# Expert stage: when its tables, its store indices and its final loads are made ready

**Trace summary.** One profiled execution on the slowest core, in us unless ns is written; L12 is line 12 of the kernel. 1 busy time (PEld: TensorE's weight loads), 2 busy tenths in 40 slices (PEclk: granted clock), 3 DMA queues, 4 the chain that ended last, 5 costly groups with the idle time before them and its releaser, 6 DMA issues.

```text
span 1194.8 us, 14559 instructions
## 1 busy us (share of the span) xinstructions
PE 1090.6 (91%) x4908; PEld 679.9 (57%) x4909; DVE 453.7 (38%) x703; ACT 286.8 (24%) x362; POOL 409.0 (34%) x382
## 2 busy tenths in 40 slices
PE   6999999999999999999999479979999977997880
PEld 4788888888788888888876323323333322332220
DVE  5999999454365235522211620100111100100005
ACT  5422232223354234423221301101111100110012
POOL 4544666455684355454451001111111101111110
PEclk8999999999999999999999679999999998999995
DMA  6122222222223132223256749999999999999955
GB/s 227 71 106 107 75 100 106 106 81 95 106 105 106 71 141 105 105 80 105 105 211 290 294 200 425 425 427 425 429 427 426 425 429 426 428 427 427 428 213 215
DMA packets 32331, 283.75 MB, mean 237 GB/s; under 512 B 6606, under 2 KB 6750, under 8 KB 12976
## 3 DMA queue, kind: packets, MB, share of 16 engines
q1 hardware_dynamic: 25856, 271.03, 55.8%
q0 software_dynamic: 6448, 12.36, 2.8%
HBM read 281.26 MB, written 13.63 MB: 247 GB/s over the span
## 4 chain that ended last, share of the span: by engine, by line
PE 72%; DMA 16%; DVE 4%; POOL 3%; issue 3%; ACT 0%; SPq 0%; POOLq 0%; DVEq 0%; ACTq 0%
PE mm L555 16%; DMA ew<-in_w 15%; PE mm L354 15%; PE mm L355 15%; PE mm L353 15%; PE mm L566 6%; POOL w_lo L860 2%; PE tr L540 1%; POOL sqv_sum L902 1%; PE st L547 1%; DMA xt<-in_xT 1%; PE st L471 1%; DVE x_tok L1398 1%; DMA got<-ys 1%; DVE hp_lo L1010 1%
## 5 line engine op out<-in xcount | busy, mean ns | idle before, releaser
L860 POOL TENSOR_TENSOR w_lo<-w_raw,w_hi 128x512 fp32r<-128x512 f32 x216 | 281.7, 1337 | 244.3 <-ACT w_hi L632 244.3
L555 PE MATMUL mm<-ew,xgT 128*64 128x512 f32 x1152 | 275.6, 623 | 42.5 <-DMA ew<-in_w 38.4
L353 PE MATMUL mm<-h_hi,w_hi 128*128 128x512 f32 x576 | 225.5, 391 | 0.0
L354 PE MATMUL mm<-h_lo,w_hi 128*128 128x512 f32 x576 | 224.3, 389 | 0.0
L355 PE MATMUL mm<-h_hi,w_lo 128*128 128x512 f32 x576 | 224.3, 389 | 0.0
L555 PEld LDWEIGHTS mm<-ew,xgT 128*64 128x64 f32 x1152 | 81.3, 142 | 208.8 <-issue 159.0
L1387 DVE TENSOR_TENSOR eup<-mm,esig 128x256 f32<-128x256 f32 x36 | 15.3, 424 | 410.5 <-ACT esig L812 410.5
L1080 DVE SCALAR_TENSOR_TENSOR tr<-zb_pad,par,tr 128x512 f32<-128x512 f32 x232 | 154.7, 739 | 0.0
L566 PE MATMUL mm<-ew,eactT 128*64 128x512 f32 x576 | 130.7, 595 | 1.0 <-ACT eactT L817 1.0
L632 ACT ACTIVATE w_hi<-w_raw 128x2048 fp32r<-128x2048 f32 x54 | 103.2, 1912 | 116.4 <-PE mm L355 109.1
L353 PEld LDWEIGHTS mm<-h_hi,w_hi 128*128 128x128 f32 x576 | 108.1, 188 | 23.4 <-issue 0.7
(11 more groups left out here) (260 smaller groups left out, 1200.2 us busy)
## 6 DMA issues: line engine op xcount, KB each, us to landing
ew<-in_w SPq DMA_DIRECT2D x96, 2048.0 KB, 29.3
w_raw<-in_stream SPq DMA_DIRECT2D x54, 1024.0 KB, 4.7
got<-ys SPq DMA_DIRECT2D x8, 512.0 KB, 7.2
w_raw<-in_stream SPq DMA_DIRECT2D x4, 512.0 KB, 8.9
xt<-in_xT SPq DMA_DIRECT2D x4, 512.0 KB, 8.4
x1T<-in_xT POOLq DMA_DIRECT2D x1, 2048.0 KB, 10.4
hs<-h SPq DMA_DIRECT2D x4, 512.0 KB, 5.2
out_dram<-x_tok SPq DMA_DIRECT2D x4, 512.0 KB, 2.6
```

The source lines that it names most:

```text
L353: nc.tensor.matmul(acc[:, :], w_hi[s][:, j, k, :], hi[:, k, :], start=(k == 0), stop=False)
L354: nc.tensor.matmul(acc[:, :], w_hi[s][:, j, k, :], lo[:, k, :], start=False, stop=False)
L555: last = nc.tensor.matmul(mm[s][0][j * SLOTS:(j + 1) * SLOTS, :], xgT[:, k, s * SLOTS:(s + 1) * SLOTS], ew13[w][:, k, j, :], start=(k == 0 ...
L860: last = TTo(w_lo[s][:, :, at_k, :], w_raw[s][:, :, at_k, :], w_hi[s][:, :, at_k, :].bitcast(F32), ALU.subtract)
```

**Old kernel.**

| what | before |
|---|---|
| median of 3 runs | 1199.71 us |
| lowest and highest run | 1198.91 and 1199.8 us |
| the profiled execution | 1196.72 us |
| its span in the trace | 1194.8 us |
| TensorE busy | 1090.6 us (91%) |
| VectorE busy | 453.7 us (38%) |
| GpSimd busy | 409.0 us (34%) |
| ScalarE busy | 286.8 us (24%) |
| items worked off | 36 (18 pairs) |

**Task.**

```python
g_idx = jnp.argmax(group_logits, axis=-1)              # one of 4 groups
top_logit, top_idx = lax.top_k(exp_logits, TOP_K)      # 2 of its 8 experts
top_w = jax.nn.softmax(top_logit, axis=-1) * g_p
expert = (g_idx[:, None] * EXPERTS_PER_GROUP + top_idx).reshape(-1)
...
def expert_block(args):
    xe, e = args
    return (jax.nn.silu(xe @ w1[e]) * (xe @ w3[e])) @ w2[e]
...
y = jax.ops.segment_sum(yb * slot_w[:, None], slot_tok, num_segments=t + 1)[:t]
...
x = x + hier_moe(rms_norm(x, norm_ffn[l]), ...)
return rms_norm(x, norm_final)
```

**Patch.** Four places are touched. The step that makes `row_y` stands behind `tab_ready` instead of ahead of the steps that make `tab`, and raises `rows_ready` a second time. TensorE runs two products of constants between the row products and its wait for `tab_ready`; nothing reads their result. GpSimd copies both store indices of a pair at the head of the loop, ahead of fetching the next rows, after the previous store of that buffer has landed. The eight final loads are issued by SyncE and ScalarE, four each. The number of items of an expert is counted from max(count, 1), so that an expert without tokens has one item too.

```diff
--- before.py
+++ after.py
@@ -48,6 +48,7 @@
 SUMS_AFTER = 1
 PLAIN = 4
 WARM = 4
+WARM_ROWS = 2
 CREDIT = 2
 LO_PIECES = 4
 TAPS_IN_B, TAPS_IN_C, TAPS_IN_A = 14, 149, 2
@@ -335,8 +336,7 @@
 
             sp.wait_ge(S["all_stored"], 1)
             for t in range(TT):
-                for k in range(2):
-                    sp.dma_start(got[k][t][:, :], ys[k * T + t * P:k * T + (t + 1) * P, :]).then_inc(gathered[t], 16)
+                sp.dma_start(got[0][t][:, :], ys[t * P:(t + 1) * P, :]).then_inc(gathered[t], 16)
             for t in range(TT):
                 sp.wait_ge(S["fin_ready"], t + 1)
                 sp.dma_start(out[t * P:(t + 1) * P, :], x_tok[:, t, :]).then_inc(S["out_done"], 16)
@@ -529,6 +529,8 @@
             last.then_inc(S["rows_ps"], 1)
 
 
+            for _ in range(WARM_ROWS):
+                nc.tensor.matmul(mm[0][1][:, :], ident, cst[:, 0:T], start=True, stop=True)
             pe.wait_ge(S["tab_ready"], 1)
             pe.sem_inc(S["m13_half"], 1)
             pe.sem_inc(S["m13_done"], 1)
@@ -842,6 +844,9 @@
             copy_T(n + 1, 1)
             copy_y(n + 1, 1, stored)
 
+            act.wait_ge(S["all_stored"], 1)
+            for t in range(TT):
+                act.dma_start(got[1][t][:, :], ys[T + t * P:T + (t + 1) * P, :]).then_inc(gathered[t], 16)
             for t in range(TT):
                 act.wait_ge(S["both_added"], t + 1)
                 A(junk[:, :], x_tok[:, t, :], ACT.Square, accum_out=sum_sq[:, t:t + 1]).then_inc(S["ss_ready"], 1)
@@ -954,12 +959,17 @@
                 pool.sem_inc(S["x_fetch"], 1)
                 fetch_rows(next_rows[:, :])
 
+            def store_rows(i, s, stored):
+
+                if stored is not None:
+                    pool.wait_ge(y_st[s], stored)
+                nc.gpsimd.tensor_copy(item_rows[s][:, :], row_y[:, s, ds(i, 1)]).then_inc(S["y_rows"], 1)
+
             def store(i, s):
 
                 n = 2 * i + s
+                pool.wait_ge(S["y_rows"], n + 1)
                 pool.wait_ge(S["y_copied"], n + 1)
-                nc.gpsimd.tensor_copy(item_rows[s][:, :], row_y[:, s, ds(i, 1)]).then_inc(S["y_rows"], 1)
-                pool.wait_ge(S["y_rows"], n + 1)
                 pool.sem_inc(S["y_store"], 1)
                 nc.gpsimd.indirect_dma_start(
                     ys_halves, bass.IndirectOffsetOnAxis(ap=item_rows[s][:, :], axis=0), ey[s][:, :], None,
@@ -977,7 +987,15 @@
             fetch_rows(row_x[:, 1:2])
             pool.wait_ge(S["tab_ready"], 1)
             pairs = pool.value_load(tab[0:1, T_N:T_N + 1], min_val=PAIRS_MIN, max_val=ITEMS // 2)
-            with pool.Fori(0, pairs) as i:
+            pool.wait_ge(S["rows_ready"], 2)
+            store_rows(0, 0, None)
+            store_rows(0, 1, None)
+            fetch_pair(0 + 2)
+            store(0, 0)
+            store(0, 1)
+            with pool.Fori(1, pairs) as i:
+                store_rows(i, 0, 16 * i)
+                store_rows(i, 1, 16 * i)
                 fetch_pair(i + 2)
                 store(i, 0)
                 store(i, 1)
@@ -1303,7 +1321,7 @@
             dve.wait_ge(S["ranks_ps"], 1)
             count = st[0][:, TT * E:(TT + 1) * E]
             cmp = scr[:, 0:E * 8].rearrange("p (e b) -> p e b", e=E)
-            step(TTo(cmp, over(count, [P, E, 8], 2), over(cst[:, C_THR:C_THR + 8], [P, E, 8], 1), ALU.is_gt))
+            step(STT(cmp, over(count, [P, E, 8], 2), 1.0, over(cst[:, C_THR:C_THR + 8], [P, E, 8], 1), ALU.max, ALU.is_gt))
             step(V.tensor_reduce(blocks[:, E // 2:], cmp, AX.X, ALU.add))
             sums, n = blocks, 0
             for shift in (1, 2, 4, 8, 16):
@@ -1340,9 +1358,6 @@
             step(TTo(row_x[:, :], past[:, :], filled[:, :], ALU.add))
             dve.sem_inc(S["rows_ready"], 1)
 
-            dve.wait_ge(S["rows_ps"], 2)
-            step(STT(row_y[:, :, :].rearrange("p s i -> p (s i)"), mm[1][1][:, 0:2 * RUNS], 2.0,
-                     half_of[:, :, :].rearrange("p s i -> p (s i)"), ALU.mult, ALU.add))
             step(V.tensor_reduce(itemf[:, :], owner, AX.X, ALU.add))
             step(TS(itemf[:, :], itemf[:, :], float(E - 1), None, ALU.min))
             thirds = scr[:, 0:ITEMS * TURNS].rearrange("p (i j) -> p i j", j=TURNS)
@@ -1359,6 +1374,10 @@
             step(TS(tab[:, T_TURN:T_TURN + ITEMS], turnf[:, :], 16.0, None, ALU.mult))
             step(TS(tab[:, T_BUF:T_BUF + ITEMS], buff[:, :], float(RING), None, ALU.add))
             dve.sem_inc(S["tab_ready"], 1)
+            dve.wait_ge(S["rows_ps"], 2)
+            step(STT(row_y[:, :, :].rearrange("p s i -> p (s i)"), mm[1][1][:, 0:2 * RUNS], 2.0,
+                     half_of[:, :, :].rearrange("p s i -> p (s i)"), ALU.mult, ALU.add))
+            dve.sem_inc(S["rows_ready"], 1)
 
             dve.wait_ge(S["exp_ready"], 2)
             step(V.tensor_reduce(gden[:, :], gexp[:, :, :], AX.X, ALU.add))
```

**Estimate beforehand.** The prediction took the weight stream to bound the expert stage. Tables 3.0, products and transposes 0.5, last store 0.8 and final loads 0.7 us summed to 5.0 us, giving 1194.7 us, range 1192.2 to 1197.2 us.

**Outcome.** About level: a run takes 0.4% less time than it did.

The kernel after takes 1194.08 us (median of 6 runs, 1192.37 to 1195.81), the kernel before 1199.06 us (6 runs, 1198.33 to 1199.8). The ratio is 0.996 with a 95% interval of 0.9949 to 0.997; between the medians lie 5.0 us. The profiled execution of the kernel after took 1194.98 us, its span is 1193.2 us.

The account below looks back on a forecast made before the run.

Parts of the forecast that it names:

- the tables come 3.0 us sooner: Before the expert loop: row_y behind tab_ready no longer makes VectorE idle 2.87 us; tables about 3.0 us sooner, near 687.6 us.
- the weight stream, which bounds the loop: Expert stage: DMA holds about 425 GB/s from first refill to last expert, so bringing the tables forward moves the end.
- The end of the kernel: After the last expert: forecast at 1.5 us, 0.8 us at the last store and 0.7 us at the final loads.
- the last store: Kernel end: the 0.18 us index copy and part of the 0.86 us before the store leave the path, 0.8 us.
- the loads over two queues: Kernel end: two issuing queues bring the second pair of loads forward, the first a little too; 0.7 us.
- The two constant products: TensorE before the transposes: 1.7 us at the upper clock, 3.4 us at the lower; 0.5 us gain counted with shorter transposes.
- the first expert's first product was expected to run slow: Start of the expert loop: the gap after the transposes stays, so the first product still runs slow.
- the idle time ahead of the first product: TensorE between transposes and first product: a gap while VectorE fills xgT, expected to stay.
- counting one item for every expert: Item count: costs nothing if no expert is empty; otherwise a nineteenth pair, about 1206 us. Slower overall had chance 0.06.
- GpSimd's earlier index copies: Within the expert loop: the earlier copies lie off the path; no gain or loss counted.

**Why the prediction came out right, and which of its steps did not hold.**

The main cause of the measured 5.0 us is the order of the steps on VectorE ahead of the expert loop. The forecast said that the tables come 3.0 us sooner when the `row_y` step no longer makes VectorE wait for TensorE's row products, and that the weight stream, which bounds the loop, passes the whole shift on to the end. The tables came 2.96 us sooner (10.81 us instead of 13.77 us from the start of the `is_q` step to the last table step). From the first refill to the last expert's first product all eight traces take 446.4 to 446.7 us, so what the refill gains arrives at the end. With that step alone moved in the kernel before, the time fell by 3.1 us (ratio 0.9974, interval 0.9964 to 0.9984); with it alone put back in the kernel after, a ratio of 0.9994 (0.9983 to 1.0004) to the kernel before was left, 0.7 us of the gain.

The end of the kernel, where GpSimd's last index copy left the path and the final loads were split over two queues, was forecast at 1.5 us and is worth some 0.7 us (from the second half of the last expert to the last VectorE step 37.5 to 37.7 us in six traces, 38.3 and 38.4 us in the two with the old end); this term was sized at twice what it measured. For the last store the forecast took 0.8 us: the copy of 0.18 us and most of the 0.86 us that followed it. The store starts 1.44 us after ScalarE begins its last copy of the result `ey`, where it was 1.82 us, so 0.38 us left the path: 0.84 us still pass between the end of that copy and the indirect store, though its indices have long been there. For the loads over two queues the forecast took 0.7 us: VectorE's first addition starts 0.12 us sooner after that store (7.70 instead of 7.82 us), and from it to the last step 15.08 instead of 15.36 us pass, together 0.40 us. The section "Issuing engines are not separate DMA queues" of the Trainium skill's page "DMA: Bandwidth & Descriptors" says that issuing DMAs from several engines at once only saves the time on the sequencer that it takes to initiate them. The traces show that saving: issuing took 4.79 us for eight loads on one queue, and 1.97 and 2.03 us for four on each of two.

The two constant products, which TensorE runs ahead of its wait for the tables, were forecast at a gain of 0.5 us together with the faster transposes behind them, and the first expert's first product was expected to run slow all the same. This last step held in only one of two traces of the kernel after. In one, the products ran at 3.78 us, pushed the transposes back by 0.5 us and left the first product slow: from the last table step to the refill 11.45 us, no better than the 11.37 us before. In the other the clock rose in time and stayed up over the 3.22 us for which TensorE idles ahead of the first product: 48 entries took 10.52 us instead of 12.11 us, the transposes 1.05 us instead of 1.69 us, and the refill came after 8.73 us. Without the products the time is at a ratio of 0.9968 and 0.9969 to the kernel before in two series, with them at 0.996 and 0.9963: about 0.6 to 1.1 us on average. This size is not settled, since the intervals (0.9959 to 0.9979 for the longer series without them, 0.9949 to 0.997 with them) overlap. Added up, that is 3.0 us for the tables, 0.7 us for the end and 0.6 to 1.1 us for the products. So the forecast of 1194.7 us came close to 1194.1 us partly by luck, as errors offset each other: the end brought some 0.8 us too little, and the products probably somewhat more than was counted. A further term was not forecast at all: in the traces of the kernels with both the moved step and the new end, the mixer ahead of all this is through some 0.9 us sooner, which began within its first 25 us; no run shows whether that belongs to the change.

The forecast put the idle time ahead of the first product down to VectorE filling `xgT`. VectorE is done with that 1.43 us after the transposes end (690.93 us); for the other 1.79 us the profile shows no wait of TensorE. In the code its queue reads two entries of the table there and branches on them. That this takes the 1.79 us was not tested; if it does, the same chain has that much left in it.

The forecast that counting one item for every expert, empty or not, costs nothing agrees with the traces, which have 36 items before and after; no run took this part away by itself. GpSimd's earlier index copies did not hold up the loop: TensorE waited for weights 13 times in each of the two first traces, 39.2 us in all and 38.4 us before, and never for gathered rows.

Why do the two first profiled executions differ by only 1.6 us in their spans? The one of the kernel after lost 2.59 us in the first half of the last expert, where TensorE had idled 4.01 us and then ran 16 entries in 6.25 us; the one of the kernel before had idled 2.29 us there and ran them in 3.65 us. The profiled execution of the kernel before was also a quick one, 1196.72 us beside a median of 1199.06 us, and that of the kernel after a little slow, 1194.98 us beside 1194.08 us. It is not the change that decides the last expert: the kernel before with only its end changed shows 5.31 us after 4.00 us of idling, and the kernel after, in a second trace, 3.65 us after 2.31 us.

**What to carry to other kernels.**

Where a stream of weights bounds a loop, look for the instruction that releases the first transfer that had to wait, and shorten the chain that leads to it: here one small step of 0.21 us, placed ahead of what the stream waited for, cost 3 us by its wait. A step that has to wait should stand behind every step of its engine that does not need its result. And compare two traces stretch by stretch before comparing their spans: one execution can hide half of a gain of 5 us in a place that has nothing to do with the change.

**What the runs showed of the hardware.**

TensorE's clock is worth several us here, and it varies from execution to execution of one kernel. In the eight traces, the first 16 entries of the last expert took 3.65 us in the five where TensorE had idled 2.3 us before them, and 5.31 to 6.66 us in the three where it had idled 4.0 us. Which of the two comes goes with the expert before: in the five its products ran slow (5.35 us for 16 entries, after 2.8 us of idling), they ended later, the wait for the last weights was shorter, and the clock stayed up; in the three they ran at the full clock from the start (3.6 us). Before the loop, TensorE was busy for 7 us with the row products and the granted clock stayed at 0.50 (1.2 GHz); with the two constant products behind them and the transposes at once after these, it came up to 1.00 (2.4 GHz), at 687 us in one execution and near 689 us in another. In an idle gap of 3.22 us it fell in the second, before the first product, and not in the first. Where 2.26 us of idling lay between the products and the transposes, in the kernel after with the `row_y` step put back ahead of the table steps, it stayed at 0.50 until after the first product had begun (1.94 us for the transposes, 12.71 us for 48 entries). The section "Part 1: The HAM clock gate (the "warmup" mystery)" of the Trainium skill's page "TensorE: Matmul & The Clock Gate" says that activity releases a throttled default and that the moment of it varies from run to run; the two traces of the kernel after agree on the second, with a rise at 687 us and near 689 us and 8.73 and 11.45 us from the tables to the refill, while the 7 us of row products were activity that did not release it. The clock is also a likely source of the scatter of the times, 1195.81 to 1201.67 us in 20 runs of the kernel before, though no run removed it.
